# Prompt projection started on raw tiles, inverse root applied after staging

## The chip, the cores and the metric

The kernel runs on one core of a Trainium2 chip. The metric is the device time of one execution in microseconds (us), as the median of several executions. The core has five engines that run their own instruction streams: PE (TensorE, matrix products into PSUM), ACT (ScalarE), DVE (VectorE), POOL (GpSimd) and SP (SyncE, which here issues the DMAs). They meet only through semaphores.

## The reference

The reference is one inference step of a decoder layer on 1024 prompt tokens and 8 x 4 sample tokens, 1056 columns in all. What matters for the change is its beginning:

```python
def _rmsnorm(x, g):
    y = xf * lax.rsqrt(jnp.mean(xf * xf, axis=-1, keepdims=True) + EPS) * g
h = _rmsnorm(x, W['g_pre_mix'][l])
proj = h @ W['w_in'][l]
qa, fa, ia, ga, qb, kb, vb, uc, gl = jnp.split(proj, _split_points(), axis=-1)
```

Behind it stand three parallel branches (a gated linear recurrence, stick-breaking attention over qb, kb, vb, and a convolution over a gated part uc), their gated sum, an output projection, and a feed-forward block of width 4096. Keys and values kb, vb are outputs too. The mean of squares runs over the 1024 model channels of one token. The inverse root is one number per token, so it can be multiplied in before or after the product with w_in; the weight g is one number per channel and must be in before it.

## The kernel before, in words

**Layout.** Activations are held transposed: channels on the 128 partitions, the 1056 tokens along the free dimension. x is 8 tiles of 128 channels (xT, in the arena). A projection unit makes 128 output channels for all tokens: for each k of 8 input tiles, three products (high part of the weights with high part of h, high with low, low with high), each in three groups of 352 columns, so 72 matmuls into three PSUM banks. High parts are roundings to the fast float format, low parts the remainders; `product` at L597 issues them. POOL makes the two parts of each unit's weights: a cast (L409) and a subtract (L411), in `split_unit2`, released by the landing of the weights and by the end of the unit two before.

**The start.** SP issues, in this order, eight loads of x tiles, the parameters (which hold the norm weight), the masks, the page table, then weight loads (`load_unit2`, L402); from the third on each waits for POOL's split of the unit two before. ACT squares each x tile (L1361) into two alternating buffers, PE totals the squares over channels and tiles by products with a matrix of ones (L937, a 4-byte product that the trace shows as two records per matmul), ACT takes logarithm and exponential of the sum (L1366, L1368) to get the inverse root rs1. DVE multiplies tile f in place by norm weight and rs1 (L1840), ACT copies the result to h_hi (L1371), DVE subtracts to h_lo (L1844), and PE runs step f of unit 0 when h_lo of that tile is there. Units 0 to 4 (`first_unit`) are the keys, values, queries, and the two halves of the convolution input. They alternate between PSUM banks 0 to 2 and 3 to 5. ACT stages each unit from PSUM to SBUF (kT, vT, qT, ua, ug; L1376, L1377), and PE may reuse a bank once the unit two before is staged.

**Behind it.** A loop over four head groups follows (`group` of every engine). Its first work hangs on unit 4 being staged; PE then mixes further projection units (three of each group's remaining ones run ahead in SP's loads) with attention products. SP reads the page table into registers, waits for the last h_lo, and issues the loads of the group. The order of all this is written out by hand, one stream for each engine, and semaphore counts tie the streams. The DVE casts of the masks (L1836, L1837) stand at the very start of DVE's stream.

Of the kernel before, what the change touches and what calls it, by code (L numbers as in the profile page):

```python
# [13 lines left out]
P = 128  # L14
# [4 lines left out]
G = 3  # L19
# [110 lines left out]
def build(nc, dr):  # L130
    ctx = ExitStack()
    with ctx:
        def sem(name):
            return ctx.enter_context(nc.semaphore(name))
# [105 lines left out]
        def A(off, n, rows=slice(0, P)):  # L240
            return ar[rows, off:off + n]
# [8 lines left out]
        xT = A(0, KD * T).rearrange("p (k t) -> p k t", k=KD)  # L250
        sq1 = A(KD * T, 2 * T).rearrange("p (k t) -> p k t", k=2)
        rs1 = A((KD + 3) * T, T)
# [3 lines left out]
        S = lambda name, per=0, before=0: Signal(sem(name), per, before)  # L256
        const_in = sem("const_in")
        pages_in = sem("pages_in")
# [4 lines left out]
        h_rstd = sem("h_rstd")  # L263
        h_full = sem("h_full")
        hi_set = sem("hi_parts_set")
        lo_set = sem("lo_parts_set")
        O0, M0, H0 = KD, KD + 12, 2 * KD + 12

# [62 lines left out]
        gate_ready, m_seq = sem("gate_ready"), sem("mixed_chain")  # L331
        x4_in = sem("x_again_in")
        mix_read, mix_sq, sq_used = sem("mix_read"), sem("mix_squared"), sem("square_added")
# [269 lines left out]
        def _(sp):  # L603
            for f in range(KD):
                sp.dma_start(xT[:, f, :], dr["xT"][f * P:(f + 1) * P, :]).then_inc(x_in[f], 16)
            sp.dma_start(pk[:, :], dr["params"]).then_inc(const_in, 16)
            sp.dma_start(mask_f, dr["masks"]).then_inc(const_in, 16)
            sp.dma_start(pages[:, :], dr["pages"]).then_inc(pages_in, 16)
            for u in range(PRE):
                load_unit2(sp, u, 0, B_COLS[u])  # L610
            for jj in range(3):
# [3 lines left out]
                    for i in range(NSEQ * NPG)]  # L615
            sp.wait_ge(lo_set, KD)
            ksv = A(A_KS, 2048).rearrange("p (b g n) -> p b g n", b=NSEQ, g=NPG)
# [19 lines left out]
            def group(p, more):  # L637
# [19 lines left out]

                wait_apart(sp, staged.at(p, -3))
                sp.dma_start(dr["k_out"][bass.ds(p * P, P), :], kT[:, :]).then_inc(kv_stored.sem, 16)
# [254 lines left out]
        def _(pe):  # L914
# [9 lines left out]
            def first_unit(u, ks):  # L924

                if 0 in ks:
                    pe.wait_ge(w_split, u + 1)
                    if u > 1:
                        pe.wait_ge(staged.sem, u - 1)
                mm = product(pe, u % 2, ks, KD, hh, hl, 3 * (u % 2))  # L930
                if KD - 1 in ks:
                    mm.then_inc(unit_done, 1)

            def square_sum(sq, b0, f):

                for g in range(G):
                    mm = pe.matmul(ps[:, b0 + g, 0:GW], ones[:, :], sq[:, g * GW:(g + 1) * GW],  # L937
                                   start=(f == 0), stop=(f == KD - 1))
                return mm


            pe.wait_ge(ones_set, 2)
            for f in range(KD):
                pe.wait_ge(x_squared, f + 1)
                square_sum(sq1[:, f % 2, :], 3, f).then_inc(x_summed, 1)
            for k in range(KD):
                pe.wait_ge(lo_set, k + 1)
# [403 lines left out]
        def _(act):  # L1351
# [3 lines left out]
            lnexp = lambda: act.preload_act_table_set("natural_log_exp_and_others")  # L1355
            lnexp()
            for f in range(KD):
# [5 lines left out]
            act.wait_ge(ones_set, 2)  # L1363
            psg = lambda b0: ps[:, b0:b0 + G, 0:GW]
            v3 = lambda ap: ap.rearrange("p (g t) -> p g t", g=G)
            act.activation(v3(rs1), psg(3), ACT.Ln, bias=eps[:, 0:1], scale=1.0 / D).then_inc(a_seq, 1)  # L1366
            act.wait_ge(a_seq, 1)
            act.activation(rs1, rs1, ACT.Exp, scale=-0.5).then_inc(h_rstd, 1)  # L1368
            for f in range(KD):
# [15 lines left out]

            for u in range(PRE):
                stage(u, 0, *B_DST[u], b0=3 * (u % 2))
            act.wait_ge(staged.sem, PRE)
            gate_conv()
# [28 lines left out]
            def group(p, more):  # L1418
                ch = Chain(act, a_seq, p * CHAIN_A + 1)
                v_turned.wait(act, p, 1)  # L1420
# [408 lines left out]
        def _(dve):  # L1829
# [4 lines left out]
            dve.memset(cwp[:, 0:1], 0.0).then_inc(oa_stored.sem, 1)  # L1834
            dve.wait_ge(const_in, 32)
            dve.tensor_copy(levm[:, :, :].rearrange("p l t -> p (l t)"), mask_f[:, 0:NL * P])  # L1836
            dve.tensor_copy(keep[:, :], mask_f[:, NL * P:])  # L1837
            dve.wait_ge(h_rstd, 1)
            for f in range(KD):
                dve.scalar_tensor_tensor(xT[:, f, :], xT[:, f, :], par("g_pre_mix", f), rs1, ALU.mult, ALU.mult)\  # L1840
                    .then_inc(h_full, 1)
                if f:
                    dve.wait_ge(hi_set, f)
                    dve.tensor_tensor(hl[:, f - 1, :], xT[:, f - 1, :], hh[:, f - 1, :].bitcast(F32), ALU.subtract)\  # L1844
                        .then_inc(lo_set, 1)
            dve.wait_ge(hi_set, KD)
            dve.tensor_tensor(hl[:, KD - 1, :], xT[:, KD - 1, :], hh[:, KD - 1, :].bitcast(F32), ALU.subtract)\
                .then_inc(lo_set, 1)

# [7 lines left out]
            def group(p, more):  # L1857
# [323 lines left out]
            pair_squares(0)  # L2181
            dve.wait_ge(x4_in, 16)
            edge_chain(0, 3)
# [343 lines left out]
```

## Time and profile before

| | |
|---|---|
| median of 3 runs | 2042.6 us (2041.82 to 2042.9) |
| profiled execution: time | 2040.99 us |
| profiled execution: span of the trace | 2039.2 us |
| PE, DVE, ACT, POOL busy | 94%, 70%, 41%, 33% of the span |
| first projection matmul | 29.01 us |
| end of unit 4 | 93.19 us |

Times in rows are microseconds from the start of the span, and ns where marked. A view by time gives start, duration, engine, source line, operation, what it writes and from what, the number of merged instructions, and in brackets how long the engine had been idle and who released it. The chain of waits is followed back from the last instruction of a stretch. PE's granted clock is printed as a share of 2.4 GHz. "SPq" is the DMA queue of SyncE.

### The profile page before, as it was taken

To read this page: it belongs to the slowest core of one execution; us is meant where nothing else is said; L and a number is where in the kernel's file an instruction comes from. 1 tells how busy PE (TensorE), PEld (TensorE's weight loads), DVE (VectorE), ACT (ScalarE), POOL (GpSimd) and SP (SyncE) were. 2 spreads that over 40 slices of the span, in tenths; PEclk is the share of its full clock that TensorE was granted. 3 is DMA by queue.
4 is the path that set the end of the run, shared out by engine and by line. 5 is a ranking of instruction groups with operands and counts; after the bars stand their busy time and mean duration, and the time that the engine had idled before them with its cause. 6 is when DMAs were issued, how large, how long until landed. Compare 5 with 4: busy or idle time off the path is not lost.

```text
span 2039.2 us, 34039 instructions
## 1 busy us (share of the span) xinstructions
PE 1923.6 (94%) x13470; PEld 1843.3 (90%) x13470; DVE 1434.7 (70%) x1626; ACT 831.6 (41%) x1260; POOL 676.8 (33%) x428
## 2 busy tenths in 40 slices
PE   7999999999999999999999999879999989999967
PEld 5988988989889898989999999779999989999967
DVE  4188775797468793887756842968878769777876
ACT  4136413463235622365134421564445444443322
POOL 2222222222222221222122333125545435554473
PEclk9999999999999999999999999899999999999989
DMA  4131213211141211412274424314343454444234
GB/s 151 54 110 50 63 35 118 75 43 63 57 130 43 71 46 51 124 43 74 92 225 127 135 81 147 104 60 163 128 162 128 160 207 132 142 158 135 83 87 163
DMA packets 215869, 215.03 MB, mean 105 GB/s; under 512 B 18850, under 2 KB 168994, under 8 KB 215714
## 3 DMA queue, kind: packets, MB, share of 16 engines
q1 hardware_dynamic: 215714, 212.86, 32.3%
q8 instruction: 110, 1.80, 0.4%
q14 instruction: 45, 0.37, 0.1%
HBM read 148.81 MB, written 64.01 MB: 104 GB/s over the span
## 4 chain that ended last, share of the span: by engine, by line
PE 71%; DVE 14%; ACT 5%; issue 4%; DMA 3%; POOL 1%; SPq 1%; DVEq 0%; POOLq 0%; ACTq 0%
PE psum L597 35%; PE psum L1271 24%; PE psum L990 2%; DVE arena L1907 1%; DVE arena L1991 1%; PE psum L969 1%; PE psum L435 1%; PE psum L980 1%; PE psum L1023 1%; PE psum L1047 1%; PE psum L937 1%; DVE arena L1975 1%; ACT gate_logits L1376 1%; DVE arena L2026 1%; DVE arena L2027 1%
## 5 line engine op out<-in xcount | busy, mean ns | idle before, releaser
L597 PE MATMUL psum<-h_hi,w_hi 128*128 128x352 f32 x1644 | 366.2, 331 | 18.4 <-DVE h_lo L1844 9.4
L597 PE MATMUL psum<-h_hi,w_lo 128*128 128x352 f32 x1548 | 334.6, 324 | 0.0
L597 PE MATMUL psum<-h_lo,w_hi 128*128 128x352 f32 x1548 | 334.5, 324 | 0.0
L409 POOL CAST w_hi<-w_raw 128x1024 fp32r<-128x1024 f32 x60 | 70.6, 1176 | 761.3 <-PE psum L597 743.2
L597 PEld LDWEIGHTS psum<-h_hi,w_hi 128*128 128x128 f32 x1644 | 275.2, 189 | 37.6 <-issue 24.1
L597 PEld LDWEIGHTS psum<-h_hi,w_lo 128*128 128x128 f32 x1548 | 266.4, 189 | 0.0
L597 PEld LDWEIGHTS psum<-h_lo,w_hi 128*128 128x128 f32 x1548 | 263.9, 189 | 0.0
L1907 DVE SCALAR_TENSOR_TENSOR arena<-arena,conv_w_now 128x1024 f32<-128x1024 f32 x120 | 164.9, 1374 | 2.6
L411 POOL TENSOR_TENSOR w_lo<-w_raw,w_hi 128x1024 fp32r<-128x1024 f32 x60 | 162.5, 2708 | 4.8
L1433 ACT ACTIVATE arena<-psum 128x128 f32<-128x128 f32 (+7 forms) x64 | 41.6, 649 | 137.7 <-PE psum L980 137.7
L1940 DVE TENSOR_TENSOR_SCAN arena<-arena 128x128 f32<-128x128 f32 (+7 forms) x64 | 92.6, 1448 | 2.2
L425 POOL CAST w_hi<-w_raw 128x512 fp32r<-128x512 f32 (+1 forms) x32 | 25.5, 795 | 171.8 <-PE psum L597 91.5
L1271 PE MATMUL psum<-h_hi,w_hi 128*128 128x264 f32 x320 | 67.0, 291 | 14.3 <-ACT ss L1688 8.6
L895 POOL TENSOR_TENSOR edge_w_lo<-w_raw,edge_w_hi 128x512 fp32r<-128x512 f32 x34 | 52.9, 1566 | 75.3 <-ACT edge_w_hi L1706 75.3
L1922 DVE TENSOR_TENSOR arena<-arena,params 128x128 f32<-128x128 f32 x64 | 40.8, 637 | 51.6 <-ACT arena L1448 51.6
L895 POOL TENSOR_TENSOR w_lo<-lane_sums,w_hi 128x512 fp32r<-128x512 f32 x45 | 67.6, 1511 | 24.3 <-ACT w_hi L1706 24.3
L895 POOL TENSOR_TENSOR w_lo<-w_raw,w_hi 128x512 fp32r<-128x512 f32 x27 | 42.6, 1586 | 89.0 <-ACT w_hi L1706 89.0
L1047 PE MATMUL psum<-arena 128*128 128x128 f32 x448 | 56.0, 278 | 13.2 <-DVE arena L1994 6.4
L1047 PEld LDWEIGHTS psum<-arena 128*128 128x128 f32 x448 | 52.8, 191 | 16.9 <-issue 11.8
L1376 ACT ACTIVATE gate_logits<-psum 128x1056 f32<-128x1056 f32 x24 | 25.2, 1051 | 103.1 <-PE psum L597 102.6
L895 POOL TENSOR_TENSOR edge_w_lo<-lane_sums,edge_w_hi 128x512 fp32r<-128x512 f32 x35 | 54.6, 1566 | 36.0 <-ACT edge_w_hi L1706 36.0
L1941 DVE TENSOR_TENSOR arena<-arena 128x128 f32<-128x128 f32 (+7 forms) x64 | 64.7, 1011 | 2.3
(426 smaller groups left out, 4910.9 us busy)
## 6 DMA issues: line engine op xcount, KB each, us to landing
w_raw<-in_w_in SPq DMA_DIRECT2D x60, 512.0 KB, 3.9
w_raw<-in_w_ff SPq DMA_DIRECT2D x80, 256.0 KB, 3.9
hid_d<-h_lo_plain SPq DMA_DIRECT2D x14, 1056.0 KB, 4.2
g_d<-gate_logits SPq DMA_DIRECT2D x24, 528.0 KB, 2.9
gates<-g_d SPq DMA_DIRECT2D x24, 528.0 KB, 3.7
x_again<-hid_d SPq DMA_DIRECT2D x46, 264.0 KB, 3.3
h_lo_plain<-hid_d SPq DMA_DIRECT2D x36, 264.0 KB, 3.0
h_hi_plain<-in_w_ff SPq DMA_DIRECT2D x36, 256.0 KB, 5.5
```

Of the source, the lines that this page charges most:

```text
L409: pool.tensor_copy(wh[:, s, :, :], raw[:, s, :, :]).then_inc(w_hi_set, 1)
L411: pool.tensor_tensor(wl[:, s, :, :], raw[:, s, :, :], wh[:, s, :, :].bitcast(F32), ALU.subtract).then_inc(w_split, 1)
L597: mm = pe.matmul(ps[:, b0 + g, 0:GW], w[:, k, :], x[:, k, g * GW:(g + 1) * GW], start=(k == 0 and w is w_hi and x is xh), stop=(k == kt - ...
L895: pool.tensor_tensor(lo, src, hi.bitcast(F32), ALU.subtract).then_inc(w_split, 1)
L1047: mm = pe.matmul(banks(b0, 1024)[:, c * P:(c + 1) * P], left[:, c * P:(c + 1) * P], right[:, c * P:(c + 1) * P], start=True, stop=True)
L1271: mm = pe.matmul(ps[:, b + g, 0:HB], left[w], right[x][:, g * HB:(g + 1) * HB], start=(first and w == 0 and x == 0), stop=(last and w == 1))
L1376: ins = (act.activation(v3(dst), psg(b0), ACT.Copy) if scale is None else act.activation(v3(dst), psg(b0), ACT.Copy, scale=scale))
L1433: act.activation(A(AT_AT[i], n), banks(5, n), ACT.Copy).then_inc(at_ready.sem, 1)
L1907: ins = dve.scalar_tensor_tensor(ca, up[:, w:w + TP], cwp[:, w:w + 1], ca, ALU.mult, ALU.add)
L1922: ch.mark(dve.tensor_tensor(dg, dg, neg, ALU.add))
L1940: ch.link(dve.tensor_tensor_scan(r, r, r, 0.0, ALU.add, ALU.max))
L1941: dve.tensor_tensor(z, z, l, ALU.subtract).then_inc(arg_ready.sem, 1)
```

## The change

The first three units no longer work on the normed h but on x times the norm weight, and their staged results are multiplied by the inverse root. PE interleaves units 0 and 1 tile by tile as tiles arrive; unit 2 runs on the same raw parts and, step by step, frees them; ACT and DVE overwrite them with parts of the true h, on which unit 3 starts. The squares are added over the eight tiles by DVE, and PE makes a single sum over partitions for each column group. SP's order of loads, the place of the mask casts and some waits in the loop move.

```diff
@@ sync
+            load_unit2(sp, 0, 0, B_COLS[0])
             sp.dma_start(pk[:, :], dr["params"]).then_inc(const_in, 16)
-            sp.dma_start(mask_f, dr["masks"]).then_inc(const_in, 16)
+            x_tile(0)
+            load_unit2(sp, 1, 0, B_COLS[1])
+            for f in range(1, KD):
+                x_tile(f)
+            sp.dma_start(mask_f, dr["masks"]).then_inc(masks_in, 16)
             sp.dma_start(pages[:, :], dr["pages"]).then_inc(pages_in, 16)
-            for u in range(PRE):
+            for u in range(2, PRE):
                 load_unit2(sp, u, 0, B_COLS[u])
...
-            sp.wait_ge(lo_set, KD)
+            sp.wait_ge(lo_set, 2 * KD)
+            sp.wait_ge(h_full, KD - 1 + KD + 3)
...
-                wait_apart(sp, staged.at(p, -3))
+                wait_apart(sp, staged.at(p, -1))
@@ tensor
-            def square_sum(sq, b0, f):
-                for g in range(G):
-                    mm = pe.matmul(ps[:, b0 + g, 0:GW], ones[:, :], sq[:, g * GW:(g + 1) * GW],
-                                   start=(f == 0), stop=(f == KD - 1))
-                return mm
-            pe.wait_ge(ones_set, 2)
-            for f in range(KD):
-                pe.wait_ge(x_squared, f + 1)
-                square_sum(sq1[:, f % 2, :], 3, f).then_inc(x_summed, 1)
-            for k in range(KD):
+            def square_sum(g):
+                if g == 0:
+                    pe.wait_ge(ones_set, 2)
+                    pe.wait_ge(h_full, KD - 1)
+                if g == 2:
+                    pe.wait_ge(a_seq, 1)
+                pe.matmul(ps[:, 6 + g % 2, 0:GW], ones[:, :], ss1[:, cols_g(g)], start=True, stop=True)\
+                    .then_inc(x_summed, 1)
+            for k in range(6):
                 pe.wait_ge(lo_set, k + 1)
                 first_unit(0, (k,))
-            for u in range(1, PRE):
-                first_unit(u, range(KD))
+                if k:
+                    first_unit(1, (k - 1,))
+            for k in range(6, KD):
+                pe.wait_ge(lo_set, k + 1)
+                first_unit(0, (k,))
+            first_unit(1, (5,))
+            square_sum(0)
+            square_sum(1)
+            first_unit(1, (6,))
+            square_sum(2)
+            first_unit(1, (7,))
+            for k in range(KD - 1):
+                first_unit(2, (k,)).then_inc(raw_read, 1)
+            first_unit(2, (KD - 1,))
+            for k in range(KD):
+                pe.wait_ge(lo_set, KD + k + 1)
+                first_unit(3, (k,))
+            first_unit(4, range(KD))
@@ scalar
+            act.wait_ge(const_in, 16)
             for f in range(KD):
                 act.wait_ge(x_in[f], 16)
-                if f >= 2:
-                    act.wait_ge(x_summed, f - 1)
-                act.activation(sq1[:, f % 2, :], xT[:, f, :], ACT.Square).then_inc(x_squared, 1)
-            act.wait_ge(x_summed, KD)
-            act.activation(v3(rs1), psg(3), ACT.Ln, bias=eps[:, 0:1], scale=1.0 / D).then_inc(a_seq, 1)
-            act.activation(rs1, rs1, ACT.Exp, scale=-0.5).then_inc(h_rstd, 1)
-            for f in range(KD):
-                act.wait_ge(h_full, f + 1)
-                act.activation(hh[:, f, :], xT[:, f, :], ACT.Copy).then_inc(hi_set, 1)
+                act.activation(hh[:, f, :], xT[:, f, :], ACT.Copy, scale=par("g_pre_mix", f)).then_inc(hi_set, 1)
+                if f > 3:
+                    act.wait_ge(h_full, f - 3)
+                act.activation(sq1[(f - 1) % 3] if f else ss1, xT[:, f, :], ACT.Square).then_inc(x_squared, 1)
...
+            def h_hi(f):
+                act.wait_ge(h_full, KD - 1 + f + 1)
+                if f == KD - 1:
+                    act.wait_ge(unit_done, 3)
+                else:
+                    act.wait_ge(raw_read, f + 1)
+                act.activation(hh[:, f, :], xT[:, f, :], ACT.Copy).then_inc(hi_set, 1)
+            first_stage(0)
+            for g in range(G):
+                act.wait_ge(x_summed, g + 1)
+                act.activation(rs1[:, cols_g(g)], ps[:, 6 + g % 2, 0:GW], ACT.Ln, bias=eps[:, 0:1], scale=1.0 / D)\
+                    .then_inc(a_seq, 1)
+            act.wait_ge(a_seq, G)
+            act.activation(rs1, rs1, ACT.Exp, scale=-0.5).then_inc(a_seq, 1)
+            first_stage(1)
+            for f in range(6):
+                h_hi(f)
+            first_stage(2)
+            h_hi(6)
+            h_hi(7)
+            act.wait_ge(h_full, KD - 1 + KD + 3)
+            first_stage(3)
+            first_stage(4)
@@ vector
-            dve.wait_ge(const_in, 32)
-            dve.tensor_copy(levm[:, :, :].rearrange("p l t -> p (l t)"), mask_f[:, 0:NL * P])
-            dve.tensor_copy(keep[:, :], mask_f[:, NL * P:])
-            dve.wait_ge(h_rstd, 1)
+            dve.wait_ge(const_in, 16)
+            for f in range(KD):
+                dve.wait_ge(hi_set, f + 1)
+                dve.scalar_tensor_tensor(hl[:, f, :], xT[:, f, :], par("g_pre_mix", f), hh[:, f, :].bitcast(F32),
+                                         ALU.mult, ALU.subtract).then_inc(lo_set, 1)
+                if f:
+                    dve.wait_ge(x_squared, f + 1)
+                    if f > 1:
+                        dve.wait_ge(h_full, f - 1)
+                    dve.tensor_tensor(ss1, ss1, sq1[(f - 1) % 3], ALU.add).then_inc(h_full, 1)
+            dve.wait_ge(a_seq, G + 1)
             for f in range(KD):
                 dve.scalar_tensor_tensor(xT[:, f, :], xT[:, f, :], par("g_pre_mix", f), rs1, ALU.mult, ALU.mult)\
                     .then_inc(h_full, 1)
                 if f:
...
+                    h_lo(f - 1)
+            h_lo(KD - 1)
+            for u, out in enumerate((kT, vT, qT)):
+                dve.wait_ge(staged.sem, u + 1)
+                dve.tensor_tensor(out[:, :], out[:, :], rs1, ALU.mult).then_inc(h_full, 1)
+            dve.wait_ge(masks_in, 16)
+            dve.tensor_copy(levm[:, :, :].rearrange("p l t -> p (l t)"), mask_f[:, 0:NL * P])
+            dve.tensor_copy(keep[:, :], mask_f[:, NL * P:])
...
-                staged.wait(dve, p, -2)
+                staged.wait(dve, p, -1)
```

The masks' semaphore is shared with a later load of x, whose wait rises from 16 to 32; offsets of counts that the new increments move are adjusted.

## Rows read from the trace of the kernel before

**Rows 1.** The page, busy time, share of the span and instructions.

```profile
PE 1923.6 (94%) x13470; PEld 1843.3 (90%) x13470; DVE 1434.7 (70%) x1626; ACT 831.6 (41%) x1260; POOL 676.8 (33%) x428
```

**Rows 2.** Chain of waits, 0 to 110 us: start, us, what.

```profile
0.74 3.63 DMA arena<-in_xT
...
5.62 16.53 PE psum L937 x48
...
22.18 1.15 ACT arena L1366
...
23.35 1.09 ACT arena L1368
...
24.47 3.31 DVE arena L1840 x2
27.77 1.18 DVE h_lo L1844
28.95 1.23 DVE arena L1840
...
43.40 49.79 PE psum L597 x306
```

**Rows 3.** Timeline of ACT: landings of x0 and x1, stagings of units 0 and 4.

```profile
4.40 1.08 ACT L1361 ACTIVATE arena<-arena 128x1056 f32<-128x1056 f32 x1 [2.38 <-DMA arena<-in_xT]
5.70 1.08 ACT L1361 ACTIVATE arena<-arena 128x1056 f32<-128x1056 f32 x1 [0.22 <-DMA arena<-in_xT]
...
46.61 1.06 ACT L1376 ACTIVATE kT<-psum 128x1056 f32<-128x1056 f32 x1 [3.31 <-PE psum L597]
...
93.23 1.06 ACT L1376 ACTIVATE ug<-psum 128x1056 f32<-128x1056 f32 x1 [10.61 <-PE psum L597]
```

**Rows 4.** Stretches: us; PE, PEld, DVE, ACT, POOL busy; PEclk, DMA share, GB/s.

```profile
5.70:9.70 4.00, 4.00 (x7) 2.39 (x8) 0.00 (x0) 1.20 (x2) 0.00 (x0) 1.00 1.03 422
10.00:14.00 4.00, 4.00 (x16) 2.52 (x15) 0.00 (x0) 2.39 (x3) 0.00 (x0) 1.00 1.04 414
22.00:29.00 7.00, 0.14 (x1) 0.00 (x0) 4.53 (x4) 4.39 (x4) 3.35 (x3) 0.85 0.51 149
29.00:33.00 4.00, 3.99 (x14) 3.99 (x15) 4.00 (x4) 1.47 (x2) 0.00 (x0) 0.50 0.00 1
36.00:47.00 11.00, 8.77 (x49) 7.88 (x50) 9.26 (x13) 3.76 (x5) 0.26 (x1) 1.00 0.01 1
```

**Rows 5.** Issues and timeline: landings of parameters, masks, w0; first split; a weight load.

```profile
params<-in_params SPq DMA_DIRECT2D x1, 238.5 KB, 9.6
...
16.66 0.63 DVE L1836 CAST level_masks<-arena 128x896 uint8<-128x896 f32 x1 [15.64 <-DMA arena<-in_masks]
...
18.55 1.04 POOL L409 CAST w_hi<-w_raw 128x1024 fp32r<-128x1024 f32 x1 [18.10 <-DMA w_raw<-in_w_in]
19.67 2.35 POOL L411 TENSOR_TENSOR w_lo<-w_raw,w_hi 128x1024 fp32r<-128x1024 f32 x1
...
w_raw<-in_w_in SPq DMA_DIRECT2D x60, 512.0 KB, 3.9
```

**Rows 6.** Timeline of DVE and POOL where their operations meet.

```profile
107.73 2.40 POOL L411 TENSOR_TENSOR w_lo<-w_raw,w_hi 128x1024 fp32r<-128x1024 f32 x1
107.94 2.34 DVE L1922 TENSOR_TENSOR arena<-arena,params 128x128 f32<-128x128 f32 x1 [1.99 <-ACT arena L1448]
...
139.29 0.28 DVE L1922 TENSOR_TENSOR arena<-arena,params 128x128 f32<-128x128 f32 x1
...
190.78 1.09 DVE L1938 TENSOR_TENSOR arena<-arena 128x896 f32<-128x896 f32 x1 [1.55 <-ACT arena L1456]
190.84 1.93 POOL L409 CAST w_hi<-w_raw 128x1024 fp32r<-128x1024 f32 x1 [14.77 <-PE psum L597]
```

**Rows 7.** Timeline of SP's queue: issues of weight loads, then conv_prev.

```profile
6.07 79.58 SPq L402 DMA_DIRECT2D w_raw<-in_w_in  x8
...
95.47 0.70 SPq L638 DMA_DIRECT2D arena<-in_conv_prev  x1
```

More of the change, by code:

```diff
@@ L250, in build @@
         xT = A(0, KD * T).rearrange("p (k t) -> p k t", k=KD)
-        sq1 = A(KD * T, 2 * T).rearrange("p (k t) -> p k t", k=2)
+        ss1 = A(KD * T, T)
+        sq1 = [A(o, T) for o in ((KD + 1) * T, (KD + 2) * T, (KD + 4) * T + NL * P + T)]
         rs1 = A((KD + 3) * T, T)
@@ L257, in build @@
         const_in = sem("const_in")
+        masks_in = x4_in = sem("masks_then_x_again_in")
         pages_in = sem("pages_in")
@@ L262, in build @@
         x_summed = sem("x_summed")
-        h_rstd = sem("h_rstd")
-        h_full = sem("h_full")
+        raw_read = sem("x_parts_read")
+        h_full = sem("squares_added_then_h_full")
         hi_set = sem("hi_parts_set")
         lo_set = sem("lo_parts_set")
-        O0, M0, H0 = KD, KD + 12, 2 * KD + 12
+        O0, M0, H0 = 2 * KD, 2 * KD + 12, 3 * KD + 12
         w_landed = [sem(f"w_landed{s}") for s in range(2)]
@@ L331, in build @@
         gate_ready, m_seq = sem("gate_ready"), sem("mixed_chain")
-        x4_in = sem("x_again_in")
         mix_read, mix_sq, sq_used = sem("mix_read"), sem("mix_squared"), sem("square_added")
@@ L603, in _, with x_tile @@
         def _(sp):
-            for f in range(KD):
+            def x_tile(f):
                 sp.dma_start(xT[:, f, :], dr["xT"][f * P:(f + 1) * P, :]).then_inc(x_in[f], 16)
+            load_unit2(sp, 0, 0, B_COLS[0])
             sp.dma_start(pk[:, :], dr["params"]).then_inc(const_in, 16)
-            sp.dma_start(mask_f, dr["masks"]).then_inc(const_in, 16)
+            x_tile(0)
[3 more added lines that the diff above has]
+            sp.dma_start(mask_f, dr["masks"]).then_inc(masks_in, 16)
             sp.dma_start(pages[:, :], dr["pages"]).then_inc(pages_in, 16)
-            for u in range(PRE):
+            for u in range(2, PRE):
                 load_unit2(sp, u, 0, B_COLS[u])
@@ L1356, in _ @@
             lnexp()
+            psg = lambda b0: ps[:, b0:b0 + G, 0:GW]
+            v3 = lambda ap: ap.rearrange("p (g t) -> p g t", g=G)
+            act.wait_ge(const_in, 16)
             for f in range(KD):
                 act.wait_ge(x_in[f], 16)
-                if f >= 2:
-                    act.wait_ge(x_summed, f - 1)
-                act.activation(sq1[:, f % 2, :], xT[:, f, :], ACT.Square).then_inc(x_squared, 1)
-            act.wait_ge(x_summed, KD)
-            act.wait_ge(ones_set, 2)
-            psg = lambda b0: ps[:, b0:b0 + G, 0:GW]
-            v3 = lambda ap: ap.rearrange("p (g t) -> p g t", g=G)
-            act.activation(v3(rs1), psg(3), ACT.Ln, bias=eps[:, 0:1], scale=1.0 / D).then_inc(a_seq, 1)
-            act.wait_ge(a_seq, 1)
-            act.activation(rs1, rs1, ACT.Exp, scale=-0.5).then_inc(h_rstd, 1)
-            for f in range(KD):
-                act.wait_ge(h_full, f + 1)
-                act.activation(hh[:, f, :], xT[:, f, :], ACT.Copy).then_inc(hi_set, 1)
+                act.activation(hh[:, f, :], xT[:, f, :], ACT.Copy, scale=par("g_pre_mix", f)).then_inc(hi_set, 1)
+                if f > 3:
+                    act.wait_ge(h_full, f - 3)
+                act.activation(sq1[(f - 1) % 3] if f else ss1, xT[:, f, :], ACT.Square).then_inc(x_squared, 1)
             def stage(u, p, dst, scale=None, b0=0):
@@ L1384, in gate_conv, with first_stage @@
                 lnexp()
-            for u in range(PRE):
+            def first_stage(u):
                 stage(u, 0, *B_DST[u], b0=3 * (u % 2))
+            def h_hi(f):
[6 more added lines that the diff above has]
+            first_stage(0)
+            act.wait_ge(ones_set, 2)
+            for g in range(G):
[13 more added lines that the diff above has]
+            first_stage(4)
             act.wait_ge(staged.sem, PRE)
@@ L1418, in group @@
             def group(p, more):
-                ch = Chain(act, a_seq, p * CHAIN_A + 1)
+                ch = Chain(act, a_seq, p * CHAIN_A + G + 1)
                 v_turned.wait(act, p, 1)
@@ L1834, in _, with h_lo @@
             dve.memset(cwp[:, 0:1], 0.0).then_inc(oa_stored.sem, 1)
-            dve.wait_ge(const_in, 32)
-            dve.tensor_copy(levm[:, :, :].rearrange("p l t -> p (l t)"), mask_f[:, 0:NL * P])
-            dve.tensor_copy(keep[:, :], mask_f[:, NL * P:])
-            dve.wait_ge(h_rstd, 1)
+            dve.wait_ge(const_in, 16)
[8 more added lines that the diff above has]
+                    dve.tensor_tensor(ss1, ss1, sq1[(f - 1) % 3], ALU.add).then_inc(h_full, 1)
+            def h_lo(f):
+                dve.wait_ge(hi_set, KD + f + 1)
+                dve.tensor_tensor(hl[:, f, :], xT[:, f, :], hh[:, f, :].bitcast(F32), ALU.subtract).then_inc(lo_set, 1)
+            dve.wait_ge(a_seq, G + 1)
             for f in range(KD):
@@ L1842, in _ @@
                 if f:
[L1843 to L1848, printed above, removed]
+                    h_lo(f - 1)
[6 more added lines that the diff above has]
+            dve.tensor_copy(keep[:, :], mask_f[:, NL * P:])
             lb = [A(o, 1024) for o in A_L]
@@ L2181, in _ @@
             pair_squares(0)
-            dve.wait_ge(x4_in, 16)
+            dve.wait_ge(x4_in, 32)
             edge_chain(0, 3)
```

## The prediction

> **What bounds the kernel now.** Three views, in this order. The page first: TensorE is busy for 94% of the span [rows 1], so an average says nothing of one stage, and the change touches only the first 93 us. The chain of waits for that stretch comes next [rows 2]; the reader sees in it four links before TensorE does any projecting at a useful rate. The first x tile lands (0.74 + 3.63 = 4.4 us), TensorE totals squares until 22.2 us, ScalarE makes the inverse root until 24.44 us, and then VectorE's two operations per tile (1.23 + 1.18 = 2.4 us, eight times) release unit 0 tile by tile until 43.4 us. From there TensorE runs without a gap to the end of unit 4 at 93.19 us. Third, the staging operations on ScalarE give the rate [rows 3]: kT is read at 46.61 and ug at 93.23, four units apart, so a unit takes 11.65 us and one k step of a unit (9 matmuls of 352 columns) 1.456 us. Five units need 58.3 us of TensorE; they end at 93.2, so about 35 us is start-up. That is the only thing that the change can win. Everything behind unit 4 (its release, the splits, the table loads) hangs on the time at which unit 4 ends.
>
> TensorE's clock in this stretch needs care. The rows give 1.00 for 5.7 to 9.7 us, but 7 records of the same matmul fill those 4 us and 16 fill the 4 us from 10.0 [rows 4]: the same work at half the rate. So until about 9.8 us the engine was at its lower level, 1.2 GHz, and rose about 4.2 us after its first matmul. After the idle stretch 22 to 29 us it was at 0.50 (1.2 GHz) again for 29 to 33 us. The Trainium skill (TensorE: Matmul & The Clock Gate, Part 1) says that the throttled state is the default and that activity releases it; the halved record count bears this out, and a reader who believed the 1.00 printed there would make the sum below 1.6 us shorter.
>
> **The change, followed in time.** I lay out the new order with durations from the rows; times are us of the profiled span.
>
> *Landings.* x0 landed 3.66 after its issue at 0.74, x1 1.30 after it [rows 3]. The parameters landed 9.6 after an issue at 4.63, which is 14.2, and the first weights at 18.55, 1.9 after the masks (16.66) [rows 5]. A weight load by itself lands after 3.9 [rows 5]. The new queue is w0, parameters, x0, w1, x1 to x7, masks: 4.7; 5.4 (0.7 for 238.5 KB, from the 13.5 of x7 by the 1.30 pitch to 14.2); 6.7; 8.6; 9.9, and 1.3 for each further tile. All x tiles are there by 17.7.
>
> *The raw parts.* ScalarE now has two operations for each tile (1.08 each, so 2.16; that the copy multiplies by a column of the parameters has no row here, the square's 1.08 and the root's 1.15 with a bias column stand nearest, and at 1.15 it still stays inside VectorE's pace), VectorE two (lo part and add of squares). VectorE's add of two tiles has no row of its own; lower bound 1.18 (the subtract of the same shape), upper bound 1.66, half of the longest pair (3.31) in [rows 2]; I take 1.2, next to the 1.18 and 1.23 of two-operand forms of this size, so 2.4 us a tile. VectorE, not the landing (1.3), sets the pace for parts.
>
> *A cost that the diff does not name.* GpSimd splits weights while VectorE works on two SBUF operands, and the rows show that these exclude each other: a VectorE tensor_tensor issued at 107.94, just after GpSimd's started at 107.73, took 2.34 and ended when GpSimd's had; the same form takes 0.28 alone [rows 6]. The other way round, a GpSimd cast beginning 0.06 behind a VectorE operation of 1.09 took 1.93 where 1.04 is normal [rows 6]. Before, one VectorE operation of the whole preamble met this (3.31 for two of them where 2.46 would do, [rows 2]), because the other splits lay beside an idle VectorE. The Trainium skill (SBUF — State Buffer, Who interferes with whom) has this as an exclusive lock between a VectorE instruction with two SBUF inputs and a GpSimd instruction that reads SBUF, held by whichever starts first. It speaks against the change, which runs VectorE beside three splits more; without it the sum would come out at 20 us gained, the second rival.
>
> With it: w0 splits 4.8 to 8.3 (1.04 + 2.35). lo0 is wanted at 7.9 (6.75 + 1.08), runs 8.3 to 9.5 (a subtract of 2.35 and a cast of 1.04 as in [rows 5]). w1's cast is held until 9.5, its subtract runs 10.6 to 12.95. lo1, wanted at 11.0, runs 12.95 to 14.15. Then lo_k at 14.15 + 2.4(k-1): lo7 at 28.55, last add 29.75.
>
> *Units 0 and 1.* Step 0 of unit 0 starts at 9.5 and is over at 12.1 at 1.2 GHz (9 × 0.29, from 14 records in 4.0 us [rows 4]). From 14.2 TensorE has 15 more steps and never runs dry again: two units take 2.9 a tile against 2.4. What the low clock costs is the disputed term. If it rises as early as 9.5 + 4.2 = 13.7, nothing; if 4.5 after 14.2, 2.25. I take 1.65 (the gap of 2 us between step 0 and step 1 makes the late end nearer). Unit 0 ends at 14.2 + 1.65 + 12 × 1.456 = 33.3. One more step of unit 1, then the two square sums. One square sum is two records of 4.0/16 = 0.25 us or, as half of the 4.0/7 at the lower clock, 0.29 [rows 4]; I take 0.29, so three sums are six records and 1.8 us, where 48 records stood before. Their inputs (29.75) are long there. The third needs the first Ln: a third of the shape that took 1.15, so 0.4 to 1.15, I take 0.5, and step 6 of unit 1 covers it. Unit 1 ends at 33.3 + 3 × 1.456 + 1.8 = 39.5. The inverse root is ready at 38.0 + 0.5 + 1.1 = 39.65, hidden behind step 7. The upper bound for Ln (1.15) would make VectorE 0.65 later.
>
> *Unit 2* on raw parts: 39.5 to 51.15. Its weights were split at 33.3 + 3.5 = 36.8, and bank reuse waits for the staging of unit 0 (34.5). No stall.
>
> *Unit 3 is late.* VectorE starts to make h at 39.7, and in the same moment the end of unit 1 releases GpSimd for unit 3's weights. Cast, first h operation, subtract, second h operation exclude each other, 1.04 + 2.35 = 3.4 us that VectorE stands still: lo0 at 39.7 + 3 × 1.2 + 3.4 = 46.7, then 2.4 a tile. At 51.15 the next split (unit 4) takes 3.4 once more. So lo0 46.7, lo1 49.1, lo2 51.5, then lo3 57.3, lo4 59.7, lo5 62.1, lo6 64.5, lo7 65.7 (the last has no other operation before it). Unit 3 gets through steps 0 to 2 by 55.5, waits for lo3, then is paced at 2.4 and ends at 65.7 + ~1.8 = 67.5, which is 4.7 later than 51.15 + 11.65. ScalarE's copies (1.08 each) fit in the 2.4; its waits for raw_read are met, since unit 2 is ahead.
>
> *Unit 4*: 67.5 to 79.15. The three multiplies of kT, vT, qT by the root (3 × 1.2, plus unit 5's split) are over by 70.3, ScalarE stages unit 3 at 71.5, the mask casts follow (0.63 and one alike, by 74); all of it is beside unit 4, which has 5 us left. If that cover were gone they would cost 3.6.
>
> *Behind it.* SP's load of the eighth weight tile follows unit 5's split; its 10 us of page reads stand between that load (85.6) and the conv_prev load (95.47) [rows 7], 2.3 behind the end of unit 4. Now split at 72.7, conv_prev at 83.0, 3.8 behind. 1.5 us relatively later for the loads that VectorE and the sample scores want; TensorE has unit 5, 11.65 us, in front of the sample scores, as now, so I put this at 0, upper end 1.5. The moved waits in the loop (SP's stores of k and v for two stagings later, VectorE's query pads for one later) wait for units that are long staged there in rounds 2 to 4: 0.
>
> **Sum.** Unit 4 ends at 79.15 instead of 93.19: 14.0 gained. Terms: start-up 29.0 to 14.2 less clock and squares; gap filling in unit 0 (17.4 us for one unit before, now 25.3 for two with squares); lost again in unit 3, 4.7. The profiled execution (span 2039.2, time 2040.99) becomes 2025.2 and 2027.0. The median shown lies 1.6 above that time, so 2028.6.
>
> **Rivals.**
> 1. *The second and third terms are a bit off, gain 9 to 12.* Rise of the clock at the late end (+0.6), Ln at its upper bound (+0.65 on unit 3), a third VectorE operation caught in each split (+1.2 twice), SP's lag on the path (+1.5): up to 4 less, 2032.6. It needs several to go wrong; 0.15.
> 2. *No exclusion at the places I put it*, by which lo1 is at 12.4, unit 3 is never starved and unit 4 ends at about 79.15 - 1.7 - 4.7 = 72.7: gain 20.4, time 2022.2. For: the first h operation may slip in such that GpSimd waits rather than VectorE, and unit 3 has slack of 4.4 at its first step. Against: [rows 6] show both engines losing. 0.12.
> 3. *Slower: TensorE stays at 1.2 GHz.* It is fed in bursts at the start (a step, a gap, then pairs). Were the low level to hold from 14.2 until it had run units 0 to 2, 23 steps would cost 2.64 instead of 1.456, 27 more, less the 1.65 counted and 4.7 of unit 3's waits hidden: gain 14.0 - 20.9, so 2049.5. It decides once the clock is low for some 28 us beyond what I count, each of which costs half a microsecond. Against: at 36 to 47 us TensorE was busy 8.77 of 11.0 us in such bursts and stayed at 1.00 [rows 4]. 0.02.
> 4. *It gives the gain back in the first group*, because what follows unit 4 is not set by unit 4. For: SP lags. Against: the chain is TensorE's matmuls to 93.19 [rows 2], ug is staged 0.04 us after [rows 3], and staging it is what the first group waits for. Time 2040 to 2043; 0.03.
>
> **Chances and range.** The forecast as written (gain 12 to 17) has 0.68. The range 2023.0 to 2033.0 takes in rival 1 and most of the way to rival 2, and leaves out about 0.15. About 0.2% (4 us) is what can be told from no change here. Faster 0.95, same 0.03, slower 0.02.
>
> **What would show each step.** In the changed profile: first projection matmul near 9.5 us and a gap before the second step; the clock row at 0.50 or a halved rate until 14 to 18.5 us; kT staged near 33.4 us, vT near 39.6, qT near 59.6 (held behind six copies, not by TensorE), ug at 79.2; GpSimd's casts and subtracts near 9, 40 and 51 us longer than 1.04 and 2.35, or VectorE's beside them of 2 us and more; unit 3's matmuls waiting for h_lo. ug staged at 73 would say rival 2, with no long records beside the splits; ug at 79 with an end above 2035 would say rival 4. I am wrong if TensorE waits for weights or x tiles after 14 us, or if unit 3 starts late as a whole.

## The result and the profile after

The changed kernel takes 2029.7 us (median of 5 runs, 2028.11 to 2032.52) where the kernel before took 2041.82 in the same series (median of 5). The ratio is 0.9948, 95% interval 0.9934 to 0.9962: faster by 12 us. In a second series, taken with the experiments below, the change gave 2028.19 against 2042.79, ratio 0.9928 (0.9907 to 0.9949). The prediction was 2028.6.

The chain of waits of the changed kernel in its first 110 us, which answers [rows 2] (start, us, what):

```profile
2.81 7.55 DMA arena<-in_xT
...
10.38 1.19 ACT h_hi L1384
...
11.60 2.82 DVE h_lo L1880
...
14.46 20.56 PE psum L598 x117
35.02 1.18 PE psum L949 x4
36.21 1.45 PE psum L598 x9
37.65 0.61 PE psum L949 x2
...
38.87 1.10 ACT arena L1420
...
39.99 5.40 DVE arena L1894 x2
45.40 1.17 DVE h_lo L1890
...
53.76 2.02 DVE arena L1894
55.77 3.36 DVE h_lo L1890
...
63.98 14.82 PE psum L598 x90
```

TensorE works without a gap from 14.46 to 57.2 us (before, its work without a gap began at 43.40), then waits three times for low parts of h in unit 3, 3.4 us together, and then has no gap to the end of unit 4. The inverse root is no longer ahead of the first product, but it is still on the chain: between it (38.87 + 1.10) and 63.98 the chain is VectorE making h, and TensorE has unit 2 and most of unit 3 to do beside it. The entry of 5.40 is two VectorE operations of 1.23 each where nothing disturbs them, and that of 3.36 is one of 1.17.

The stagings of the same run, which answer [rows 3], the GpSimd and VectorE operations that meet near 40 and 52 us, which answer [rows 6], and TensorE's three waits in unit 3 (timeline: start, us, engine, line, what):

```profile
33.60 1.06 ACT L1392 ACTIVATE kT<-psum 128x1056 f32<-128x1056 f32 x1 [8.79 <-PE psum L598]
...
39.87 1.04 POOL L410 CAST w_hi<-w_raw 128x1024 fp32r<-128x1024 f32 x1 [2.64 <-PE psum L598]
39.99 5.40 DVE L1894 SCALAR_TENSOR_TENSOR arena<-arena,params 128x1056 f32<-128x1056 f32 x2 [10.03 <-ACT arena L1420]
...
40.99 3.29 POOL L412 TENSOR_TENSOR w_lo<-w_raw,w_hi 128x1024 fp32r<-128x1024 f32 x1
...
51.51 3.15 POOL L410 CAST w_hi<-w_raw 128x1024 fp32r<-128x1024 f32 x1 [7.24 <-PE psum L598]
...
59.19 0.75 PE L598 MATMUL psum<-h_hi,w_hi 128*128 128x352 f32 x3 [2.01 <-DVE h_lo L1890]
...
61.58 0.75 PE L598 MATMUL psum<-h_hi,w_hi 128*128 128x352 f32 x3 [0.69 <-DVE h_lo L1890]
...
63.98 0.75 PE L598 MATMUL psum<-h_hi,w_hi 128*128 128x352 f32 x3 [0.67 <-DVE h_lo L1890]
...
78.84 1.06 ACT L1392 ACTIVATE ug<-psum 128x1056 f32<-128x1056 f32 x1 [8.23 <-PE psum L598]
```

kT is staged at 33.60 (33.4 was forecast), vT at 39.87 (39.6), qT at 56.80 (59.6), ug at 78.84 (79.2). Unit 4 therefore ends 14.4 us earlier; the span is shorter by 12.4 (2039.2 to 2026.8). Where the other 2 us went is a question of its own, taken up with the second profile of the change and under "What was missed".

### The profile page after: what moved, and what is told of

Same layout as the page of the kernel before. It is cut to its first block, busy times and chain, and to the rows that moved or that the text cites. A ratio compares the mean times of both kernels' runs of the same rounds, so it can differ in the third digit from the quotient of the medians.

```text
span 2026.8 us, 33995 instructions
## 1 busy us (share of the span) xinstructions
PE 1910.3 (94%) x13428; PEld 1835.4 (91%) x13428; DVE 1463.6 (72%) x1644; ACT 840.0 (41%) x1270; POOL 686.6 (34%) x428
## 4 chain that ended last, share of the span: by engine, by line
PE 71%; DVE 15%; ACT 5%; issue 5%; DMA 2%; POOL 1%; SPq 1%; DVEq 0%; POOLq 0%; ACTq 0%
PE psum L598 36%; PE psum L1293 24%; PE psum L1012 2%; PE psum L436 2%; DVE arena L1963 1%; DVE arena L2047 1%; PE psum L991 1%; PE psum L1002 1%; PE psum L1045 1%; PE psum L1069 1%; ACT gate_logits L1392 1%; DVE arena L2031 1%; DVE arena L2082 1%; DVE arena L2083 1%; DVE arena L1894 1%
## 5 line engine op out<-in xcount | busy, mean ns | idle before, releaser
L1293 PE MATMUL psum<-h_hi,w_lo 128*128 128x264 f32 x320 | 66.6, 290 | 0.0
```

The source lines that it names most:

```text
L1293: mm = pe.matmul(ps[:, b + g, 0:HB], left[w], right[x][:, g * HB:(g + 1) * HB], start=(first and w == 0 and x == 0), stop=(last and w == 1))
```

## The experiments

Theory A is that of the prediction: the gain is start-up time that TensorE now works through; VectorE and GpSimd exclude each other and starve unit 3; the low granted clock takes a little at the start. The rivals differ from run to run and stand in the expectations. Seven kernels and the change itself were run, in two series with their own runs of the kernel before (medians 2042.79 and 2041.41).

### One part alone: squares totalled on VectorE

```diff
             pe.wait_ge(ones_set, 2)
-            for f in range(KD):
-                pe.wait_ge(x_squared, f + 1)
-                square_sum(sq1[:, f % 2, :], 3, f).then_inc(x_summed, 1)
+            pe.wait_ge(sq_added, KD - 1)
+            for g in range(G):
+                mm = pe.matmul(ps[:, 3 + g, 0:GW], ones[:, :], ss1[:, cols_g(g)], start=True, stop=True)
+            mm.then_inc(x_summed, 1)
...
+            for f in range(1, KD):
+                dve.wait_ge(x_squared, f + 1)
+                if f > 1:
+                    dve.wait_ge(sq_added, f - 1)
+                dve.tensor_tensor(ss1, ss1, sq1[(f - 1) % 3], ALU.add).then_inc(sq_added, 1)
```

> The kernel before, with one part of the change alone: VectorE adds the eight squares, TensorE makes three sums instead of 24; projections still wait for the normed h. Theory A (the gain comes from running raw units while the root is not there): the root is some 2.8 us earlier (last square 14.6, last add 15.9, three sums at 1.2 GHz 3.5, so 19.4 instead of 22.2), but VectorE's first operations on h then meet both weight splits and lose about 2.5 of it; unit 4 ends 0.3 to 2.8 us earlier than before. Theory B (totalling squares on VectorE is the larger part of the gain): 6 us or more earlier.

Measured: 2042.87 us, ratio 0.9999 (0.9988 to 1.0009). The chain of this kernel shows why nothing is left:

```profile
16.69 3.87 PE psum L939 x6
...
21.76 1.09 ACT arena L1363
...
22.88 4.85 DVE arena L1840 x2
27.73 1.17 DVE h_lo L1844
...
43.35 49.80 PE psum L599 x306
```

The root is ready at 22.85 instead of 24.44. VectorE's first two operations then take 4.85 where they took 3.31 before [rows 2], since they now start (22.88) while GpSimd still has unit 1's split to do (cast from 22.26, subtract of 3.24 from 23.38). VectorE begins the low part of tile 0 at 27.73 instead of 27.77 and the whole gain of 1.6 us is gone; TensorE's last stretch starts 0.05 us earlier. That is less than theory A's lower end of 0.3, but its mechanism is right, and theory B falls: by itself this part is worth nothing. In the change TensorE has 6 records of squares among the products instead of 48 ahead of them; what that is worth there was not tested by a run of its own.

### Two raw units instead of three

```diff
-            for k in range(KD - 1):
-                first_unit(2, (k,)).then_inc(raw_read, 1)
-            first_unit(2, (KD - 1,))
             for k in range(KD):
                 pe.wait_ge(lo_set, KD + k + 1)
-                first_unit(3, (k,))
+                first_unit(2, (k,))
+            first_unit(3, range(KD))
...
```

(SP's, ScalarE's and VectorE's waits and the multiplies by the root follow: kT and vT only.)

> The changed kernel with only units 0 and 1 on raw tiles; unit 2 waits for the parts of the true h. Theory A (VectorE's pace of 2.4 us per tile of h, from a first low part at 46.6, is hidden by unit 2 alone): TensorE idles from 39.9 to 46.6, runs unit 2 at that pace to about 63.8, units 3 and 4 end at 75.5 and 87.1; unit 4 ends 8.3 us later than with the change and 6.1 earlier than before, time about 2035 to 2037. Theory B (the third raw unit is worth little, since unit 3 starves anyway): within 3 us of the changed kernel.

Measured: 2036.97 us, ratio 0.9973 (0.9960 to 0.9985). Chain:

```profile
41.15 5.35 DVE arena L1887 x2
46.50 1.17 DVE h_lo L1883
...
62.11 26.45 PE psum L598 x162
```

TensorE idles for 6.85 us until 47.7. It then works at half the clock until 53.6 (20 products in 5.9 us, granted clock 0.50), which costs nothing in the end: it has caught up with VectorE by 57.3, waits for the low parts from there, and the last step starts at 62.11. Unit 4 ends at 88.56, 1.5 later than expected, of which 1.2 is a later end of unit 1. Compared with the change that is 9.8 us at the end of unit 4 and 8.8 in the medians (2036.97 against 2028.19). The third raw unit covers most of VectorE's 20 us of making h; even without the 1.2 it is worth more than half of the gain. Theory B falls.

### Without the splits of units 3 and 4

```diff
+            ks, n8 = (slice(0, 1), 8) if u in (3, 4) and isinstance(p, int) and p == 0 else (slice(0, KD), P)
-            pool.tensor_copy(wh[:, s, :, :], raw[:, s, :, :]).then_inc(w_hi_set, 1)
+            pool.tensor_copy(wh[:, s, ks, 0:n8], raw[:, s, ks, 0:n8]).then_inc(w_hi_set, 1)
```

(and the subtract in the same way). The kernel leaves out all but 8 columns of one tile of these two splits, so what it computes from units 3 and 4 is wrong; its matmuls are the same.

> The changed kernel with GpSimd's splits of units 3 and 4 reduced to 8 columns of one tile (their products are wrong; the matmuls are the same). Theory A (VectorE and GpSimd exclude each other, which starves unit 3): the two first operations on h take 1.3 us each instead of 5.4 together, the first low part of h is at 43.2 to 43.7, unit 3 is never starved and unit 4 ends at 74.6, 4.2 us earlier than with the change. Theory B (VectorE's own pace starves unit 3): unit 4 ends within 1 us of 78.8.

Measured: 2023.03 us, ratio 0.9903 (0.9881 to 0.9924). Timeline near 39 us, and the chain from there:

```profile
39.33 2.55 DVE L1895 SCALAR_TENSOR_TENSOR arena<-arena,params 128x1056 f32<-128x1056 f32 x2 [8.56 <-ACT arena L1421]
```

```profile
37.58 36.41 PE psum L599 x225
```

The two operations take 2.55 instead of 5.40, and from 37.58 to 74.00 TensorE has no gap: unit 3 is not starved. Unit 4 ends 4.8 us earlier than with the change, 0.7 of it because unit 0 was already over 0.7 earlier (32.94 against 33.60). 4.1 us is left for the exclusion, as expected of this run (4.2). Theory B falls: VectorE's own pace leaves TensorE without a wait. In the same series all four runs of this kernel (2020.96 to 2024.01) lie below all four of the change (2026.92 to 2029.41).

### The change again

> The changed kernel again. Both theories: unit 4 ends at 78.8 us within 1 us. What it tells apart is where the 2 us went that lie between 14.4 gained at the end of unit 4 and 12.4 gained in the span: if they were lost by a low granted clock at the end of the first group by chance (theory A), another profile has that stretch elsewhere or not at all; if by the new waits or SP's lag (theory B), the first group loses 1.5 us again at the same place, between the staging of ug at 298 us and of the gate at 319.

Measured: 2028.19 us, ratio 0.9928 (0.9907 to 0.9949). The expectation for unit 4 failed: it ended at 80.8 us, not within 1 us of 78.8. From the chain of this profile:

```profile
15.16 21.87 PE psum L598 x117
...
63.59 17.19 PE psum L598 x99
```

Stretches of the first profile of the change, then of the second (us; PE, PEld, DVE, ACT, POOL busy; PEclk, DMA share, GB/s):

```profile
14.60:17.60 3.00, 3.00 (x11) 3.00 (x12) 3.00 (x3) 3.00 (x3) 0.00 (x0) 1.00 1.04 415
17.60:20.60 3.00, 3.00 (x20) 3.00 (x19) 3.00 (x4) 3.00 (x4) 0.00 (x0) 1.00 1.03 377
62.30:65.70 3.40, 2.73 (x18) 2.43 (x17) 3.40 (x4) 1.09 (x1) 0.00 (x0) 1.00 0.00 0
```

```profile
17.60:20.60 3.00, 3.00 (x11) 3.00 (x11) 3.00 (x3) 3.00 (x4) 0.00 (x0) 1.00 1.02 380
62.30:65.70 3.40, 3.12 (x11) 2.67 (x10) 3.40 (x4) 1.98 (x2) 0.00 (x0) 0.50 0.28 84
```

The engine was still at half rate until 21.3 us in the second (11 matmuls in 3 us where the first has 20; the 1.00 printed for these stretches is no measurement, the counts tell). All of the 2.0 us comes from the start: the second step begins 0.70 later (15.16 against 14.46), because tile 1 landed later, and the same 117 products take 21.87 instead of 20.56. In the stretch where unit 3 is starved the clock fell to 0.50 for 3.4 us, and that cost nothing: it shortened TensorE's waits there, the root came 2.0 later than in the first profile (42.00 against 39.99), and unit 4 ended the same 2.0 later. Yet both spans agree, 2026.8 and 2026.6, and that is chance, since the first profile lost its 2 us elsewhere. In it 1.55 us went at the end of the first group:

```profile
298.30:304.00 5.70, 5.70 (x50) 5.54 (x50) 0.00 (x0) 4.74 (x5) 3.40 (x2) 1.00 0.26 71
304.00:307.40 3.40, 3.40 (x15) 3.40 (x14) 0.00 (x0) 1.96 (x2) 0.00 (x0) 0.57 0.37 110
```

and the same instructions in the second profile of the change, 2.0 us later, and before the change, 14.4 us later:

```profile
306.00:309.40 3.40, 3.40 (x23) 3.40 (x22) 0.00 (x0) 1.92 (x2) 0.00 (x0) 1.00 0.38 113
```

```profile
318.40:321.80 3.40, 3.40 (x23) 3.40 (x22) 0.00 (x0) 1.95 (x2) 0.00 (x0) 1.00 0.40 119
```

Theory B of this run (new waits or SP's lag take 1.5 us in the first group) falls: in the second profile that group costs what it did before, 12.43 gained at the staging of ug and 12.44 at the gate's.

### Dummy products ahead of the first step

```diff
+            def warm(n):
+                for _ in range(n):
+                    pe.matmul(ps[:, 7, 0:P], ones[:, :], ones[:, :], start=True, stop=True)
+            pe.wait_ge(ones_set, 2)
+            warm(32)
             for k in range(6):
+                if k == 1:
+                    warm(8)
                 pe.wait_ge(lo_set, k + 1)
```

> The changed kernel with dummy products of the ones matrix on TensorE before the first projection step (32) and before the second (8), into a PSUM bank that is overwritten later. In three profiles of the changed start the clock rose at 17.7, 21.3 and 19.5 us while TensorE worked through from about 14.5 to 15. Theory A (the low clock costs half the time between the second step and the rise, 1.4 to 3.4 us): the clock is at full rate before the second step, unit 0 ends at about 32.2 and unit 4 at 77.4 or a little later by where the splits meet VectorE; 1.5 to 3.5 us earlier than the changed kernel. Theory B (that stretch is paced by VectorE, so the clock is free): no gain at the end of unit 0.

Measured: 2026.04 us, ratio 0.9935 (0.9919 to 0.9951); the runs go from 2022.84 to 2030.22. Chain:

```profile
14.64 19.10 PE psum L598 x117
...
38.71 5.40 DVE arena L1902 x2
...
62.70 14.84 PE psum L598 x90
```

The same 117 products take 19.10 instead of 20.56 in the change's profile, so the low clock had cost 1.46 us there, and 2.77 in the change's second profile (21.87). Unit 0 is staged at 32.32 and ug at 77.58, as theory A has it (77.4). In the medians the gain over the change cannot be told: the ratios are 0.9935 (0.9919 to 0.9951) here and 0.9928 (0.9907 to 0.9949) there. The mechanism is shown by the profile, the benefit is not shown by the medians.

### Splits of units 2, 3 and 4 while VectorE is idle

```diff
+            if first and 2 <= u < PRE:
+                over = [(h_full, KD - 1), (unit_done, 1)] if u == 4 else [(h_full, KD - 1)]
+                w_hi, w_lo = first_slot(u)
+                wait_apart(pool, (w_landed[s], 16 * (n + 1)), *over)
+                pool.tensor_copy(w_hi, raw[:, s, :, :]).then_inc(w_hi_set, 1)
...
-                mm = product(pe, u % 2, ks, KD, hh, hl, 3 * (u % 2))
+                mm = product(pe, first_slot(u), ks, KD, hh, hl, 3 * (u % 2))
```

`first_slot` gives units 2 and 3 their own places for both parts, where fT, qA, gA and iT stand later. Unit 4's split goes to the usual place.

> The changed kernel, whole and with the full work, with GpSimd splitting the weights of units 2, 3 and 4 from 30 us on, when VectorE has added the last square and idles, units 2 and 3 into space that is unused at that time. Theory A (exclusion starves unit 3): splits of units 2 and 3 are over by 37, that of unit 4 takes at most 1.2 to 3.4 us from VectorE near 38 to 42; unit 3 is not starved; unit 4 ends at 74.7, 4.1 earlier, time about 2024. Theory B: unit 3 is starved all the same, unit 4 at 77 or later.

Measured: 2024.55 us, ratio 0.9925 (0.9910 to 0.9940). Timeline of GpSimd and VectorE, then the end of the chain:

```profile
37.80 1.04 POOL L424 CAST w_hi<-w_raw 128x1024 fp32r<-128x1024 f32 x1 [0.65 <-DMA w_raw<-in_w_in]
38.58 4.76 DVE L1913 SCALAR_TENSOR_TENSOR arena<-arena,params 128x1056 f32<-128x1056 f32 x2 [8.56 <-ACT arena L1439]
38.92 3.31 POOL L426 TENSOR_TENSOR w_lo<-w_raw,w_hi 128x1024 fp32r<-128x1024 f32 x1
```

```profile
57.73 1.18 DVE h_lo L1909
...
58.95 14.80 PE psum L617 x90
```

Unit 4 ends at 73.75, 5.1 earlier than in the change's profile; 1.4 of it is unit 0's earlier end, since the clock rose at 13.5 us by itself in this profile. So in the profile 3.7 of the 4.1 us of exclusion is got back with the whole work done. Unit 4's split did not find VectorE idle: its weights landed at 37.8, so its subtract ran into the first operations on h, which lost 2.2 us to it (4.76 instead of 2.55), and unit 3 waited 0.4 us before its last but one step. The median is lower than the change's, but from another series; the ratios, 0.9925 (0.9910 to 0.9940) and 0.9928 (0.9907 to 0.9949), do not separate the two.

### Both edits

> Both edits, the early splits and the dummy products. Theory A: the gains add, since TensorE then runs from the second step (14.5) to the end of unit 4 without a gap: 39 steps of 1.456 and 1.8 of square sums, so 73.1. Theory B (one takes the other's place): 74.5 or later.

Measured: 2022.95 us, ratio 0.9913 (0.9898 to 0.9928), the lowest median with the whole work: 18.5 us under the kernel before. All five runs (2019.39 to 2024.56) lie below all nine of the change (2026.92 to 2032.52); of the two ratios of the change, the interval of this one meets that of the second series and not that of the first. Unit 4 ended at 73.79 in the profile, 0.7 above the forecast sum: 0.4 for the wait on the late tiles of h near the end of unit 3, as in the run before, the rest in the start of the second step and in small delays between operations. In this pair of profiles the dummy products brought nothing over the early splits alone, because the clock had risen early in both (13.5 and 6.5 us); whether they do on average is open, the medians are 1.6 us apart with runs that spread over 5.

### Unit 1's weights behind tile 1

On top of both edits:

```diff
             x_tile(0)
+            x_tile(1)
             load_unit2(sp, 1, 0, B_COLS[1])
-            for f in range(1, KD):
+            for f in range(2, KD):
                 x_tile(f)
```

> As the run with both edits, and the load of unit 1's weights behind x tile 1 instead of before it. Theory A (what holds the second step until 14.4 is GpSimd's subtract of unit 1, which keeps VectorE from the low part of tile 1 for 1.6 us): the second step starts near 12.7, but unit 1's weights are ready only at 15, so of 1.8 us about 0.9 is gained: unit 4 at 72.3. Theory B (TensorE then lacks work and the clock or the next low part takes it back): 73.1 or later.

Measured: 2024.12 us, ratio 0.9917 (0.9902 to 0.9932), not to be told from both edits alone (2022.95) by the medians. Chain:

```profile
11.34 2.13 DVE h_lo L1908
13.47 3.38 DVE arena L1914
16.85 1.24 DVE h_lo L1908
...
18.13 16.21 PE psum L617 x99
```

The second step does start earlier, at 14.0, but GpSimd's subtract now falls on VectorE's first add (3.38 for 1.2), tile 2's low part is late, and TensorE waits for it until 18.13. ug is staged at 75.02, 1.2 later than with both edits alone. Theory B is right: unit 4 ends at 74.98, and the exclusion is moved from one VectorE operation to the next, not removed.

## Why the prediction was right, point by point

*The number.* The mechanism came as told: TensorE works through the start-up, VectorE and GpSimd hold each other up, and unit 4 ended 14.4 us earlier where 14.0 was forecast. That the median lies within 1.1 us of 2028.6 owes something to luck. The gain in the medians is 12.1 us in one series and 14.6 in the other, and in the profiled execution it is 12.4, at the lower edge of the 12 to 17 that were forecast, because 2 us were lost after unit 4 for which no term stood. The profiled execution took 2028.63 where 2027.0 was forecast for it.

*Landings and raw parts.* Tile 0 started at 7.33 on ScalarE (6.75 assumed), tile 1 at 10.38 (9.9), so the first low part of tile 1 was finished at 14.4 (14.15). ScalarE's copy with a scale column took 1.16 to 1.18, just above the 1.15 that had been allowed, and hid behind VectorE's 2.4 per tile, as said. The forecast that GpSimd's cast and subtract of unit 1 would each meet VectorE (cast 1.70, low part 2.81) held.

*The clock.* 1.65 us was taken; 1.46 was paid in the first profile. The bounds given there, 0 to 2.25, were too tight on one side, and the 4.5 us of the upper one came from no row: the second profile has the rise at 21.3 us, 6.1 after TensorE's second step, and its 117 products took 2.77 longer than with dummy products ahead. Unit 0 was staged at 35.61, 3.3 later than there, the other 0.5 being a later landing of tile 1. Over the change's two profiles and the runs that share its start, the rise came at 13.5, 13.7, 17.7, 19.5 and 21.3 us with nearly the same instructions before it. The term is a spread of 0 to 2.8 us, not a number.

*Square sums.* 1.18 + 0.61 = 1.8 us, Ln 0.56 each (0.5 taken).

*Unit 3.* The forecast had 3.4 us twice, lo0 at 46.7 and the end of unit 3 at 67.5. The trace has 5.40 + 1.17 after the root (46.57), so 2.9 lost the first time, VectorE standing still for 0.8 + 2.2 = 3.0 the second time, and ug staged at 78.84 instead of 79.2. The second cast waited for two VectorE operations, not for one (3.15; the shorter wait of [rows 6] had taken 1.93). That moved one wait of unit 3 from step 3 to step 4, left the sum, and is why qT was staged at 56.80 and not at 59.6: the sixth copy, behind which it stood, started at 55.81, when only the cast had held VectorE up. Unit 3's delay, put at 4.7, was 4.15: its eight steps take from 51.19 to 66.99, where 11.65 would do. Leaving the splits out gave 4.1 us back, moving them 3.7.

*Behind unit 4.* SP's conv_prev load went out at 82.10, 3.3 behind the end of unit 4 (3.8 said, 2.3 before), and cost nothing: fT is staged 14.38 us earlier, gA 14.38, the last ug of the group 14.38. The waits moved in the loop cost nothing either.

*What was missed.* That a gain of 14.4 at unit 4 is not a gain of 14.4 in the span. 1.55 us went at 304 us, where the engine fell to the low clock for 3.4 us. No step of the prediction had a place for it. It isn't a cost of the change: the kernel with squares alone runs like the kernel before up to 312 us and then loses 1.5 us in the same place, so does the kernel with both edits, and the second profile of the change loses nothing there. Three others, among them the one with early splits, lose 1.55 us near 540 us of their own time instead. The kernel before has such a fall at 798.3 us, and both profiles of the change have it at the same instructions, so it cancels. But it is a cost of reading one profile against another, about as large as one of the terms that were worked out. Of the further 0.4 us, 0.38 goes between the stagings at 571.7 and 585.9 us of the kernel before; the second profile loses 0.25 there, and the cause was not traced.

*Rivals.* Rival 1 (gain 9 to 12) came close in the number, but by none of its four terms: the clock rose inside the bounds in the first profile, Ln took 0.56, the two splits cost VectorE 2.9 and 3.0 us and not more, and SP's lag cost nothing. Its terms add up to 5.15, not to the 4 that it names, so its far end, about 2033.7, lay outside the stated range. Rival 2 (no exclusion, gain 20.4) would have ended unit 4 at 72.7; the run without the two splits ended it at 74.0 and shows that the exclusion is there and worth 4 us. Rival 3 (clock low through unit 2) did not occur, though the second profile went part of the way. Rival 4 had the right symptom, a smaller gain after the first group, but for a wrong cause and of another size.

## What to carry to other kernels

Where a per-row scale stands between loading and a matrix product, work on unscaled data until the scale is there, and count how much of such work is needed: here two units left TensorE waiting 8.9 us for the scaled tiles, three left 3.4, and none once two of GpSimd's splits were out of the way. Before moving VectorE work, lay GpSimd's operations on the same time axis, since wherever a two-input VectorE operation met GpSimd's casts and subtracts here, one of the two took longer; a split that is moved has to land where VectorE is idle, or it only changes its victim. Compare two profiles at the same instruction in several places, not only at the end.

## What the runs showed of the hardware that was not expected

The time at which TensorE's clock rose at the start varied from 13.5 to 21.3 us between five executions whose instruction streams there were the same or nearly so. In each TensorE did one step at half rate (from 10.0 to 10.8 us on), paused for 1.5 us, and then worked without a gap from 14.5 to 15.3 us on. In two of them, among them the run with early splits, the clock rose within that step or pause (rows below from the timeline of that run: three products in 1.08 and then in 0.65 us); in the other three 3.2, 4.4 and 6.1 us after the work without a gap had begun. With dummy products from 1.09 us on it had risen by 6.5 us at the latest.

```profile
11.96 1.08 PE L617 MATMUL psum<-h_hi,w_lo 128*128 128x352 f32 x3
...
15.10 0.65 PE L617 MATMUL psum<-h_lo,w_hi 128*128 128x352 f32 x3
```

The Trainium skill (TensorE: Matmul & The Clock Gate, Part 1) also has the point of the rise vary from run to run, but by half a microsecond either way. Here it varied by 7.8 us, and 0 to 2.8 us were lost by it; the measurement decides. The falls to 0.50 later on also sit at different places in repeated runs of one kernel: the one at 304 us cost 1.55 us, the one at 62 us nothing, since TensorE was waiting there anyway. The 0.4% spread of the runs of one version (2022.84 to 2030.22) is of the size that a few falls like the first would give; that they make it was not shown, since only one execution of each is profiled.

VectorE was held up by GpSimd in an operation with a single input too. The cast of the masks to one byte takes 0.63 us in [rows 5]; behind the change it met unit 5's subtract (68.49 to 71.78) and took 2.82. It lay beside unit 4's products and cost nothing.

```profile
69.44 2.82 DVE L1903 CAST level_masks<-arena 128x896 uint8<-128x896 f32 x1
```
